# Hybrid HGRN2 / S5 decoder step on one core: order of work in the recurrence levels, the output norm and the power tables

**Trace summary.** How to read it: one execution, slowest core, us unless ns; L and a number is a source line. 1 busy time by engine, 2 the same in 40 slices (tenths; PEclk the granted TensorE clock), 3 DMA queues, 4 the chain that set the end, 5 groups by cost and what they waited for, 6 DMA issues and landing times.

```text
span 1876.1 us, 24248 instructions
## 1 busy us (share of the span) xinstructions
PE 1641.6 (88%) x9535; PEld 1214.9 (65%) x9537; DVE 1000.8 (53%) x1032; ACT 755.7 (40%) x680; POOL 226.5 (12%) x170
## 2 busy tenths in 40 slices
PE   6899766888499999978896699999999999999994
PEld 4576534665277767665575577777777777777773
DVE  1571144334500000055313688888888887888887
ACT  1341100230011110021112677676777767677773
POOL 0012022100599000010000100000000000000020
PEclk8899767797699999978897899999999999999997
DMA  9447444314943323324553799999989999999993
GB/s 280 133 147 230 151 135 134 133 48 133 350 140 128 134 94 119 122 89 149 170 208 117 252 329 367 328 382 322 382 308 393 343 367 355 344 370 338 382 325 110
DMA packets 241286, 438.08 MB, mean 234 GB/s; under 512 B 18869, under 2 KB 163014, under 8 KB 240968
## 3 DMA queue, kind: packets, MB, share of 16 engines
q1 hardware_dynamic: 224278, 404.71, 61.1%
q10 hardware_dynamic: 14226, 20.22, 3.1%
q0 software_dynamic: 2720, 12.26, 2.0%
HBM read 411.13 MB, written 26.02 MB: 233 GB/s over the span
## 4 chain that ended last, share of the span: by engine, by line
PE 43%; issue 43%; DVE 7%; DMA 4%; ACT 1%; POOL 1%; SPq 0%; POOLq 0%; DVEq 0%; ACTq 0%
PE PS L768 10%; PE PS L793 5%; PE PS L567 4%; PE PS L917 4%; DMA ring<-in_ada_w 3%; PE PS L519 2%; DVE arena L1382 2%; PE PS L604 2%; PE PS L668 2%; PE PS L752 2%; PE PS L649 2%; PE PS L550 1%; PE PS L531 1%; DVE xh L1406 1%; PE PS L836 1%
## 5 line engine op out<-in xcount | busy, mean ns | idle before, releaser
L1001 PE MATMUL PS<-exact 128*112 128x512 f32 (+1 forms) x3360 | 760.1, 385 | 27.8 <-DVE exact L1382 27.8
L1001 PEld LDWEIGHTS PS<-exact 128*112 128x112 f32 x3360 | 564.7, 176 | 205.4 <-DVE exact L1382 38.4
L1382 DVE TENSOR_TENSOR exact<-arena,exact 128x2048 fp32r<-128x2048 f32 (+1 forms) x160 | 346.9, 2182 | 75.4 <-ACT exact L1308 74.4
L1308 ACT ACTIVATE exact<-arena 128x2048 fp32r<-128x2048 f32 (+1 forms) x160 | 292.4, 1832 | 131.9 <-PE PS L1001 131.9
L1382 DVE TENSOR_TENSOR exact<-ring,exact 128x2048 fp32r<-128x2048 f32 (+3 forms) x128 | 255.7, 2009 | 67.0 <-ACT exact L1308 66.7
L1308 ACT ACTIVATE exact<-ring 128x2048 fp32r<-128x2048 f32 (+2 forms) x128 | 216.5, 1706 | 58.6 <-PE PS L1001 58.5
L768 PE MATMUL PS<-xh,ring 128*128 128x320 f32 x704 | 192.6, 437 | 23.5 <-DVE xh L1406 23.5
L768 PEld LDWEIGHTS PS<-xh,ring 128*128 128x128 f32 x704 | 135.6, 193 | 80.6 <-DVE xh L1406 24.0
L1382 DVE TENSOR_TENSOR arena<-arena 128x512 f32<-128x512 f32 (+10 forms) x155 | 107.4, 728 | 73.6 <-ACT arena L1164 51.4
L1924 POOL TENSOR_TENSOR exact<-ring,exact 128x256 fp32r<-128x256 f32 x8 | 20.6, 2578 | 726.6 <-ACT exact L1308 726.6
L1382 DVE TENSOR_TENSOR arena<-work,PS 128x320 f32 x22 | 10.7, 488 | 182.6 <-PE PS L768 182.6
(11 more groups left out here) (232 smaller groups left out, 1364.0 us busy)
## 6 DMA issues: line engine op xcount, KB each, us to landing
arena<-in_moe_w_in SPq DMA_DIRECT2D x80, 1024.0 KB, 7.2
ring<-in_ada_w SPq DMA_DIRECT2D x48, 1024.0 KB, 6.7
ring<-in_moe_w_in SPq DMA_DIRECT2D x48, 1024.0 KB, 7.0
arena<-in_moe_w_out SPq DMA_DIRECT2D x48, 1024.0 KB, 7.4
ring<-in_moe_w_out SPq DMA_DIRECT2D x32, 1024.0 KB, 7.6
arena<-in_moe_w_in SPq DMA_DIRECT2D x32, 768.0 KB, 6.0
ring<-in_moe_w_in SPq DMA_DIRECT2D x32, 768.0 KB, 4.6
ring<-in_ffn_w_in SPq DMA_DIRECT2D x22, 1024.0 KB, 6.5
```

The costliest lines, as they stand in the source:

```text
L1001: last = pe.matmul(out, a[x], w[y], start=first and m == 0, stop=end and m == 2)
L1308: A(wparts[0][:, j % HRING, 0:n], eslab(j)[:, 0:n], ACT.Copy).then_inc(sem("rounded"), 1)
L1382: return V.tensor_tensor(out, a, b, op)
```

**Timings so far.**

| | us |
|---|---|
| median of 3 runs (lowest to highest) | 1883.48 (1877.54 to 1884.96) |
| the profiled execution: its time, its span | 1877.94, 1876.1 |
| PE busy, DVE busy, ACT busy, POOL busy in the span | 1641.6, 1000.8, 755.7, 226.5 |
| levels of tile 2, with unit 0's start | 179.8 to 200.4 |
| levels of tile 0, from the end of tile 2 | 220.6 to 332.2 |
| levels of tile 1, from the end of tile 0 | 340.3 to 404.7 |
| from the last scores to the last pair of the output norm | 404.7 to 438.0 |
| projection; norm ahead of the SwiGLU | to 471.7; to 504.8 |

**Reference program.**

```python
def step(state, inp):                       # one chunk of the recurrence, per head (8 heads, dk = dv = 128)
    qi, ki, vi, gi = inp                    # gi = log of the decay
    b = jnp.cumsum(gi, axis=2)
    o_inter = jnp.einsum('bhtd,bhde->bhte', qi * jnp.exp(b), state)
    decay = jnp.exp(jnp.where(causal, b[:, :, :, None, :] - b[:, :, None, :, :], -jnp.inf))
    scores = jnp.einsum('bhtd,bhsd,bhtsd->bhts', qi, ki, decay)
    o = o_inter + jnp.einsum('bhts,bhse->bhte', scores, vi)
    ...
o = _rmsnorm(o, gnorm_w) * jax.nn.silu(g)   # the output norm, per head and token
m = o @ hgrn_w_out
x = x + g1 * m                              # g1, scale, shift: "modulation", silu(c) @ ada_w + ada_b
h = _rmsnorm(x, norm_w) * (1.0 + sc2) + sh2 # the norm ahead of the dense SwiGLU
```

**Patch.** On PE, the sample state and the turn come right after the keys, then g, then `mod_rows`, each last in its unit. `mod_rows` now sits in units 0 to 11 (3 and 11 included), g in 12, 13, 15, 17. ACT takes the exponentials two units ahead and DVE makes the keys one unit ahead (`weigh`), before it merges the former level. The output norm of tile 0 and of the samples is moved into the units of tile 1: squares at the end of tile 0, sums in units 12 and 13, roots one unit later, reciprocals two units later; silu of g goes to unit 18's start on ACT. After tile 1 only its own 128 tokens are left, in two halves of four heads (512 elements). DVE folds in the last prompt state after that. POOL's tables also wait for the norm ahead of the SwiGLU.

```diff
-        mod_at = {u: q for u, q in zip(free_units, pairs1)}
+        mod_at = {u: q for u, q in enumerate(pairs1)}
-        g_at = {u: j for j, u in enumerate(free_units[13:17])}
+        g_at = {u: j for j, u in enumerate((12, 13, 15, 17))}
+        early = {12: (slice(0, P), 4), 13: (slice(NP, T), 8)}
@@ PE, loop over units, after the keys @@
+                if u in sample_at:
...
+                    last.then_inc(sem("state0_psum"), 1)
+                if u in turn_at:
+                    take_bank4("mod_ready", turn_at[u] + 1)
+                    mod_turn(turn_at[u], 4)
                 if u in g_at:
...
                 if u in mod_at:
                     mod_rows(mod_at[u], 0, 5)
                     mod_rows(mod_at[u], 1, 5)
-                if u in turn_at:
...
-                if u in sample_at:
...
+                if u in early:
+                    pe.wait_ge(sem("o_squares"), e + 1)
+                    pe.wait_ge(sem("state1_ready"), 1)
+                    if e:
+                        pe.wait_ge(sem("o_root"), e)
+                    for part in range(H // group):
+                        last = pe.matmul(PS[:, 6 + part, :], const[:, C_ONE:C_ONE + P], hb[:, part * group:(part + 1) * group, cols], ...)
+                    last.then_inc(sem("o_sums"), 1)
@@ PE, after the units @@
+            for p in range(2):
+                pe.wait_ge(sem("o_squares"), 3 + p)
+                pe.matmul(PS[:, 2 + p, :], const[:, C_ONE:C_ONE + P], hb[:, 4 * p:4 * p + 4, P:NP], ...).then_inc(sem("o_sums"), 1)
@@ ACT, loop over units @@
+                for v in range(0 if u == 0 else u + 2, min(u + 3, len(units))):
+                    if units[v][1]:
+                        decay(ekq[decayed.index(v) % 4][:, :, 0:TOK[units[v][0]]])
+                if u - 1 in early:
+                    act.wait_ge(sem("o_sums"), e + 1)
+                    A(hf[:, :, cols]..., PS[:, 6:6 + H // group, :]..., ACT.Sqrt, ...).then_inc(sem("o_root"), 1)
                 if u - 1 in g_at:
...
+                    if g_at[u - 1] == 3:
+                        A(hg, hg, ACT.Silu).then_inc(sem("g_ready"), 1)
                 if u - 1 in mod_at: mod_copy(mod_at[u - 1], 5)
@@ DVE, loop over units @@
+                for v in range(0 if u == 0 else u + 1, min(u + 2, len(units))):
+                    if units[v][1]:
+                        weigh(v)
                 if u - 1 in masked and u != unit_end.get(units[u - 1][0]):
                     add_level(u - 1)
...
                 if u in sample_at:
...
+                if u in turn_at:
+                    mod_bias(turn_at[u], 4)
+                if u - 2 in early:
+                    dve.wait_ge(sem("o_root"), list(early).index(u - 2) + 1)
+                    V.reciprocal(hf[:, :, cols], hf[:, :, cols])
@@ DVE, after the units @@
+            for cols, group in early.values():
+                step(V.scalar_tensor_tensor(hT[:, :, cols], ho[:, :, cols], vecs[:, 48:49], hg[:, :, cols], ...))
+                tt(hT[:, :, cols], hT[:, :, cols], hf[:, :, cols], ALU.mult)
+            latest = lambda x, p: x[:, 4 * p:4 * p + 4, P:NP]
+            for p in range(2):
+                dve.wait_ge(sem("o_squares"), 3 + p)
+                V.scalar_tensor_tensor(latest(hT, p), latest(ho, p), vecs[:, 48:49], latest(hg, p), ALU.mult, ALU.mult)
+            for p in range(2):
+                dve.wait_ge(sem("o_root"), 3 + p)
+                step(V.reciprocal(latest(hf, p), latest(hf, p)))
+                tt(latest(hT, p), latest(hT, p), latest(hf, p), ALU.mult).then_inc(sem("o_ready"), 1)
+            dve.wait_ge(sem("state_psum"), 2)
...
@@ POOL, ahead of the power tables @@
+            pool.wait_ge(sem("h_ready"), 2)
```

More of the change, by code:

```diff
@@ L399, in _ @@
             sp.wait_ge(sem("hgrn_out"), 32)
-            sp.wait_ge(sem("o_ready"), H // 2)
+            sp.wait_ge(sem("o_ready"), 2)
             load(kept_late, prep, "ld_kept")
@@ L656, in _ @@
                 last.then_inc(sem("keys_used"), 1)
+                if u in sample_at:
+                    h = sample_at[u]
+                    pe.wait_ge(sem("vmask_ready"), h + 1)
+                    if h:
+                        pe.wait_ge(sem("state0_new"), h)
+                    for half in range(2):
+                        last = pe.matmul(PS[:, 6 + half, :], hkt[0:64, 2, h * P:(h + 1) * P],
+                                         vmasks[h % 2][0:64, half * 4:half * 4 + 4, :], start=True, stop=True)
+                    last.then_inc(sem("state0_psum"), 1)
+                if u in turn_at:
+                    take_bank4("mod_ready", turn_at[u] + 1)
+                    mod_turn(turn_at[u], 4)
                 if u in g_at:
@@ L676, in _ @@
                     mod_rows(mod_at[u], 1, 5)
-                if u in turn_at:
-                    take_bank4("mod_ready", turn_at[u] + 1)
-                    mod_turn(turn_at[u], 4)
-                if u in sample_at:
[L681 to L688, removed]
+                if u in early:
+                    cols, group = early[u]
+                    e = list(early).index(u)
+                    pe.wait_ge(sem("o_squares"), e + 1)
[3 more added lines that the diff above has]
+                    for part in range(H // group):
+                        last = pe.matmul(PS[:, 6 + part, :], const[:, C_ONE:C_ONE + P],
+                                         hb[:, part * group:(part + 1) * group, cols], start=True, stop=True)
+                    last.then_inc(sem("o_sums"), 1)
                 if u + 1 != unit_end[i]:
@@ L732, in _ @@
                     last.then_inc(sem("state_psum"), 1)
[L734 to L742, removed]
+            for p in range(2):
+                pe.wait_ge(sem("o_squares"), 3 + p)
+                pe.matmul(PS[:, 2 + p, :], const[:, C_ONE:C_ONE + P], hb[:, 4 * p:4 * p + 4, P:NP], start=True, stop=True)\
+                    .then_inc(sem("o_sums"), 1)
+            pe.wait_ge(sem("o_root"), 4)
             for dt in range(KT):
@@ L1196, in _ @@
                     A(st1.rearrange("p (c h) e -> p c (h e)", c=2), PS[:, 6:8, :], ACT.Copy).then_inc(sem("state1_ready"), 1)
[L1197 to L1202, removed]
+                    act.wait_ge(sem("o_read"), 3)
+                    for cols, group in early.values():
+                        A(hb[:, :, cols], ho[:, :, cols], ACT.Square).then_inc(sem("o_squares"), 1)
+            for p in range(2):
+                act.wait_ge(sem("o_read"), 4 + p)
+                A(hb[:, 4 * p:4 * p + 4, P:NP], ho[:, 4 * p:4 * p + 4, P:NP], ACT.Square).then_inc(sem("o_squares"), 1)
+            for p in range(2):
+                act.wait_ge(sem("o_sums"), 3 + p)
+                A(hf[:, 4 * p:4 * p + 4, P:NP], PS[:, 2 + p, :].rearrange("p (h t) -> p h t", h=4), ACT.Sqrt,
                   bias=epst[:, 0:1], scale=1.0 / P).then_inc(sem("o_root"), 1)
@@ L1568, in _, with weigh @@
             dve.wait_ge(sem("ld_late"), 48)
+            def weigh(u):
+                i, L = units[u]
+                n = TOK[i]
+                dve.wait_ge(sem("decays_ready"), decayed.index(u) + 2)
+                halves = lambda ap: ap.rearrange("p h (b w) -> p h b w", w=2 * L)
+                e, k, q = (halves(x) for x in (ekq[decayed.index(u) % 4][:, :, 0:n], hk[:, :, i * P:i * P + n],
+                                               hq[:, :, i * P:i * P + n]))
+                tt(e[:, :, :, 0:L], e[:, :, :, 0:L], k[:, :, :, 0:L], ALU.mult)
+                tt(e[:, :, :, L:], e[:, :, :, L:], q[:, :, :, L:], ALU.mult).then_inc(sem("keys_ready"), 1)
             def add_level(u):
```

53 lines of the change are left out of this document (19 added, 34 removed).

**Estimate beforehand.** The levels were taken as a to-and-fro chain between PE and DVE, no engine near its limit. Terms -2.4 - 37.6 + 3.0 - 14.0 - 13.7 = -64.7 gave 1819 against the median 1883.48, forecast as 1818 us, range 1800 to 1842.

**Effect.** New time over old: 0.9623, so faster.

The changed kernel takes 1811.66 us (median of four, 1805.6 to 1816.6) against 1883.31 (1877.54 to 1884.96): ratio 0.9623, 95% interval 0.9583 to 0.9664, or 71.6 us less. Forecast: 1818, range 1800 to 1842. A second set of six runs gave 1808.04 and 0.9599 (0.9567 to 0.9631).

A forecast was written before the change was run, and what follows sets the result against it.

The forecast's parts named there:

- Tile 0: Levels of units 4 to 11: from 111.6 us to 74 by the new order on PE, -37.6 (bounds -49 and -26).
- X4: End of the state's matmuls in unit 4, forecast 4.0 us after the start of tile 0's levels.
- the 5 us set aside for the clock: Tile 0's steps summed to 69 us; 74 was taken to allow for some half-clock stretches.
- No wait for slabs: Tile 0: slabs asked for at least 7 us ahead, loads taking 5.4, so no wait in the sum.
- Tile 1: Levels of units 12 to 19: from 64.4 us to 67.4, waits removed but sums and reciprocals added, +3.0 (bounds -3 and +12).
- Output norm: From the last scores: 33.3 us to 18.2, with 1.1 more for projection matmuls, -14.0 (bounds -16 and -9).
- Norm ahead of the SwiGLU: Eight `tensor_scalar` fall from 16.41 us beside POOL to 2.66 through POOL's new wait, -13.7 (bounds -13.8 and -10).
- Tile 2: Levels of units 0 to 3, 20.6 us: the last slab lands earlier, so old states start earlier, -2.4 (bounds -6 and +4).
- (a): Rival: lookahead works, but PE stays at half clock and POOL holds DVE longer; total -44, 1839 us, chance 0.17.
- (b): Rival: PE all but continuous at near full clock, tile 0 at 63, tile 1 at 62; -83, 1801 us, chance 0.12.
- (d): Rival: the levels gain nothing, another wait replacing PE's, and only the norms count; -28, 1855 us, chance 0.08.
- (c): Rival: slower, merging behind next keys that POOL holds up; tile 0 mean unit over 17.3, +57, 1940 us, chance 0.03.

The follow-up runs named there:

- experiment 2: Kernel before the change, with only PE's order altered: sample state and turn right behind the keys, ahead of `mod_rows`; 1848.31 us, ratio 0.9838.
- experiment 4: Changed kernel with the sample state put back behind `mod_rows` and ACT's copy of those rows ahead of the exponentials; 1826.16 us, ratio 0.9698.
- Experiment 8: Changed kernel with the two early reciprocals moved later, to units 16 and 18 behind the merging; 1810.32 us, ratio 0.9606.
- experiment 11: Changed kernel with late reciprocals, POOL's arguments from unit 13 held, ACT's `mod_rows` copy before exponentials, early roots behind g's copies; 1798.0 us, ratio 0.9552.
- experiment 1: Kernel before the change, with only POOL's tables made to wait for the norm ahead of the SwiGLU; 1869.68 us, ratio 0.9924.

**Why the prediction was right.**

- **Tile 0, -37.6 forecast, -37.0 measured.** The reading of rows 2, that PE's fillers in front of the state's matmuls make the two engines take turns, is shown by experiment 2 (-29.3 by that order alone); that the order is the only remedy is not, as experiment 4 shows. The steps came out unevenly: from the start to X4 6.7 instead of 4.0 (1.8 of it the state's matmuls at the lower clock, 0.9 the zeroing of the banks ahead of the keys, which the sum left out), then 7.5, 5.3, 8.5, 12.8, 9.0 and 21.5 for units 10 and 11, where 6.5, 6.5, 8.3, 11, 9.5 and 19.5 stood; the 5 us set aside for the clock were used up. In unit 10 DVE's scaling ended 1.0 us before POOL's row of eight did, not 0.6 after it as I had read; unit 11's keys and state, both at the lower clock, took 3 us more than I had put. "No wait for slabs" was wrong by 1.5 us in unit 6, and this was one of my signs of being wrong: loads took 5.0 to 9.3 us to land there, median 6.9, not 5.4.
- **Tile 1, +3.0 forecast, +2.9.** The reciprocals' wait was put at 3.3 and is 3.02, with keys 16 at 3.61 behind it; the waits of the turns were 0.9 and 0.5 instead of 1.5 and 1.0. Experiment 8 shows the first as a cause (-5.2), experiment 11 the second, as a wait that goes (tile 1 -1.0, within what variants differ by). The 2.4 us set aside for the clock were used by g of unit 13 (10.47 instead of 8.85) and by keys 16.
- **Output norm, -14.0 against -16.3.** 18.2 was forecast for the norm itself and 18.1 came; the missing 2.3 is the projection, which I made 1.1 longer and which got about 1 shorter. That its first half block runs in the gap was in the sum; what was not is the clock, which was 0.78 in the first 10 us of what was left before and is 1.00 from 386.0 on now.
- **Norm ahead of the SwiGLU:** -13.7, as forecast, and alone (experiment 1).
- **Tile 2, -2.4 against -0.3.** The mis-sized term is the load, put at 5.4 us from issue to landing. Four slabs of units 1 to 3 were waited for, 0.8, 1.25, 1.6 and 1.4 us. Loads issued there took 7.5 on median:

```profile
ring<-in_ada_w SPq DMA_DIRECT2D x8, 1024.0 KB, 7.5
DMA to landing us min/median/max: 5.1/7.5/8.4
```

From 197.0 to 203.1 the DMA engines moved 383 GB/s, at a DMA share of 1.09. At that rate a slab of 1024 KB needs 2.7 us, the eight of tile 2 some 22 (an estimate), where its levels take 20.3. So the pair moved into unit 3 met the rate of the transfers, and not only the distance of three slabs at which they are asked for. No run separates the two; in experiment 2, without that pair, tile 2's levels take 18.0.
- **Not in the sum at all:** the two ends of tiles, -3.4 and -3.0, with the same instructions. Old states and values ran at a granted clock of 0.82 instead of 0.67, the end of tile 0 at 0.89 instead of 0.52. PE came into the latter from rows, with 0.3 us of idle time where there were 3.8, and into the former from levels at a clock of 1.00 instead of 0.83. That this is the reason is argued; no run isolates it. These 6.4 us are luck for the total: the stretches beat the forecast by 6.2, and the other differences cancel.
- **The table loads.** Each is 1.28 us; it starts within 0.02 of the end of the instruction before it, and the next one starts 0.02 after it (315.87, 317.17), beside g. The second 1.38 us of the Trainium skill (ScalarE: Activation LUTs, What ACT_TABLE_LOAD costs) does not appear in this trace.
- **Rivals.** (a), (b) and (d) are excluded by tile 0's 75.1 and tile 1's 67.3, (c) by units of 5 to 13 us. Its mechanism, though, is there once: 7.46 in unit 10. What placing `mod_rows` in units 3 and 11 and g in 12, 13, 15 and 17 brings or costs by itself was not tested.

**What to carry to other kernels.**

In a loop that passes work round several engines, put what another engine waits for first in each queue and the filler last, on every queue: a copy that was ready, behind an exponential made two units ahead on ACT, cost 19.6 us once the order on PE made it matter. Don't add up what such remedies gain one by one: they can cure the same wait (experiments 2 and 4). Read what a stage gained together with what was moved into its neighbour (17.3 gained, 10.8 paid), and look there for the next gain. After closing a gap expect more than its length where the granted clock was low before, and judge small steps by stretches of the trace when the medians spread by 5 us, looking at the very wait that should go, for a stretch too can differ by 1 to 2 us untouched.

**What the runs showed of the hardware.**

- DVE operations with two SBUF inputs, and `tensor_scalar` on SBUF, get through beside POOL one per POOL instruction (16.41 for eight of 0.33) or not even that: a single one of 1.2 us took 7.46 beside a row of eight POOL instructions (9.24), so several of POOL's went ahead of it. Those with a PSUM input keep their 1.22. That they hold each other up agrees with the Trainium skill (SBUF — State Buffer, Who interferes with whom), by which a DVE instruction in a 2-port mode and GpSimd shut each other out for a whole instruction, and a DVE instruction with two SBUF inputs contends with a GpSimd one that reads SBUF.
- DVE's fp32 reciprocal costs 6.4 to 6.5 ns per element of a partition (6.54 for 1024, 3.35 for 512), over five times a `tensor_tensor` with PSUM (1.22 for 1024).
